# Mixture-of-experts step on one core: order of the tail's scaling and rounding, source of two norm weights, and the block that uses the prefetch regions

**Profile.** The page is one execution under the profiler, slowest core; times in us unless marked ns, Lnnn a source line. Parts: engine busy times, 40 slices in busy tenths (PEclk is TensorE's granted clock), DMA queues, the critical chain, the costliest instruction groups (busy, mean ns, idle before and its releaser), DMA issues.

```text
span 1555.0 us, 38382 instructions
## 1 busy us (share of the span) xinstructions
PE 1498.0 (96%) x16304; PEld 853.0 (55%) x16304; DVE 730.9 (47%) x1619; ACT 242.8 (16%) x443; POOL 104.0 (7%) x136
## 2 busy tenths in 40 slices
PE   8999999999999999999999999999999999999397
PEld 8999999998443334433344334433344333343196
DVE  5357333344445335453354434453344543455474
ACT  5433322232100000000000000000000000001244
POOL 1000000000000000100000000000000000000140
PEclk9999999999999999999999999999999999999699
DMA  7411922353989999999999999999999999999551
GB/s 253 161 55 55 312 83 82 139 196 123 378 330 400 407 409 409 410 396 408 408 410 405 399 406 409 408 391 403 402 403 403 394 401 403 404 401 365 204 183 45
DMA packets 83467, 491.93 MB, mean 316 GB/s; under 512 B 13950, under 2 KB 19174, under 8 KB 30052
## 3 DMA queue, kind: packets, MB, share of 16 engines
q1 hardware_dynamic: 76260, 473.51, 77.7%
q0 software_dynamic: 7056, 17.56, 3.3%
q10 hardware_dynamic: 96, 0.07, 0.0%
HBM read 478.45 MB, written 29.79 MB: 327 GB/s over the span
## 4 chain that ended last, share of the span: by engine, by line
PE 73%; DMA 12%; SPq 5%; DVE 5%; ACT 2%; issue 2%; POOL 0%; POOLq 0%; DVEq 0%; ACTq 0%
PE ps L2257 34%; PE ps L2267 17%; PE ps L1908 9%; DMA raw<-w_up 8%; PE ps L2098 3%; SPq L609 3%; DMA raw<-w_ple_chunks 2%; PE ps L1848 2%; PE ps L1849 2%; PE ps L1850 2%; PE ps L2254 1%; SPq L597 1%; DVE hq L1727 1%; PE ps L1972 1%; ACT S L831 1%
## 5 line engine op out<-in xcount | busy, mean ns | idle before, releaser
L2257 PE MATMUL ps<-raw,xT 128*32 128x512 f32 x6072 | 663.9, 594 | 6.3 <-DMA raw<-w_up 6.3
L2257 PEld LDWEIGHTS ps<-raw,xT 128*32 128x32 f32 x6072 | 191.7, 110 | 461.5 <-issue 417.4
L2267 PE MATMUL ps<-raw,acT 128*32 128x256 f32 x6144 | 338.0, 379 | 2.9 <-DMA raw<-w_down_rows 2.9
L2267 PEld LDWEIGHTS ps<-raw,acT 128*32 128x32 f32 x6144 | 199.7, 110 | 148.5 <-issue 18.6
L1621 DVE TENSOR_SCALAR gl<-ps 128x256 f32<-128x256 f32 x96 | 34.8, 418 | 456.3 <-ACT gl L1004 456.3
L1654 DVE STREAM_TRANSPOSE acT<-arow 32x192 f32<-32x192 f32 x512 | 189.1, 369 | 7.4
L1645 DVE STREAM_TRANSPOSE xT<-xg 32x256 f32<-32x256 f32 x372 | 161.7, 435 | 15.3 <-DMA xg<-m_rows,ius 9.7
L1004 ACT ACTIVATE gl<-ps 128x256 f32<-128x256 f32 x96 | 29.9, 385 | 668.9 <-PE ps L2257 668.9
L1908 PE MATMUL ps<-aTh,wh 128*128 128x272 f32 x512 | 107.3, 291 | 1.5 <-DVE qTl L1312 1.0
L1908 PE MATMUL ps<-aTh,wl 128*128 128x272 f32 x512 | 106.0, 288 | 0.0
L1908 PE MATMUL ps<-aTl,wh 128*128 128x272 f32 x512 | 105.6, 288 | 0.0
(11 more groups left out here) (385 smaller groups left out, 1306.5 us busy)
## 6 DMA issues: line engine op xcount, KB each, us to landing
raw<-w_up SPq DMA_DIRECT2D x253, 1024.0 KB
raw<-w_down_rows SPq DMA_DIRECT2D x128, 1024.0 KB
raw<-w_mix SPq DMA_DIRECT2D x25, 1024.0 KB
y_rows<-c_zero SPq DMA_DIRECT2D x4, 2176.0 KB, 21.4
yk<-y_rows SPq DMA_DIRECT2D x8, 1024.0 KB, 8.3
raw<-w_ple_chunks SPq DMA_DIRECT2D x4, 1024.0 KB, 7.8
ahead<-w_up SPq DMA_DIRECT2D x3, 1024.0 KB, 15.5
xin<-x_prompt SPq DMA_DIRECT2D x4, 512.0 KB, 6.7
```

The source lines that it names most:

```text
L2257: ins = mmul(ps[32 * j:32 * j + 32, b, :], xT[:, k, 32 * g:32 * g + 32], w[:, 512 * q:512 * q + 512], start=False, stop=(k == UPC - 1))
L2267: ins = mmul(ps[32 * j:32 * j + 32, bank + b, 0:LB], a, raw[slot][:, D * (k % 2) + LB * q:D * (k % 2) + LB * q + LB], start=(k == 0), stop ...
```

**Old kernel.**

| what | value |
|---|---|
| median of three runs | 1551.65 us (1550.14 to 1553.39) |
| profiled execution | 1556.83 us, span 1555.0 us |
| TensorE matmul busy | 1498.0 us (96%) |
| VectorE, ScalarE, GpSimd busy | 730.9, 242.8, 104.0 us |
| moved by DMA | 491.93 MB, mean 316 GB/s |
| DMA busy share, 440 to 460 us | 0.73 (274 GB/s) |
| DMA busy share, 460 to 1400 us | 1.01 to 1.02 |
| TensorE idle before the first matmul that reads `yl` | 18.78 us |
| granted TensorE clock, 1452 to 1464, 1464 to 1482, 1482 to 1500 us | 0.54, 0.55, 1.00 |
| landing after issue: `gple`, `gfin` | 26.4 us, 13.4 us |

**Reference program.**

```python
h += mixer(rmsnorm(h))                      # 512 prompt rows and 32 sample rows, D = 1024
logits = m @ w_router + b_router            # m = rmsnorm(h)
top_v, top_i = top_k(logits, 4); gate = softmax(top_v)     # 4 of 32 experts
for each block of rows of one expert e:     # here up to 96 rows
    u = m[rows] @ w_up[e] + b_up[e]         # (1024 x 2048)
    x_glu, x_lin = min(u[0::2], 7), clip(u[1::2], -7, 7)
    y[rows] = (x_glu * sigmoid(1.702 * x_glu) * (x_lin + 1)) @ w_down[e] + b_down[e]
h += sum_k gate_k * y_k
h += sigmoid(rmsnorm(h, g_ple) @ w_ple_gate) * (p @ w_ple)
out = rmsnorm(h, g_final)
```

**Patch.** ScalarE and VectorE scale the rows of block nb-2 ahead of the rounding and splitting of gate chunks 2 and 3. The rounding of chunk 4 moves behind the last block's `yh`, its splitting behind the first tile's `n_low`. VectorE adds tile 0's rows (`add_rows(0)`) behind the last block's `yl`. The norm weights `gple` and `gfin` are read from arrays that hold the row 128 times, in place of a broadcast read. The `ahead` regions hold the first three up chunks of block 20 in place of block 1. Blocks 1 to 19 load all their chunks into `raw`, and block 20 skips three loads where block 2 did. The load of gate chunk 1 follows block 21 in place of block 2. The loops over blocks are split at block 20.

```diff
@@ -67,6 +67,7 @@
 BLK = UPC + DNC
 PEEL = 3
+STASH = 20
 MAXOVER = (T * TOPK - NEXP) // CAP
@@ -581,7 +582,7 @@
             sp.wait_ge(tab_done, 1)
             for l in range(3):
-                sp.dma_start(ahead[l][:], w_up[1, l]).then_inc(ahead_in, 16)
+                sp.dma_start(ahead[l][:], w_up[STASH, l]).then_inc(ahead_in, 16)
@@ -597,11 +598,11 @@
                                  bs_dram[bass.ds(e_cur, 1), j, 0:2 * FF].rearrange("e (q n) -> (e q) n", n=512)).then_inc(bup_in, 16)
                 for l in range(UPC if first else BLK):
-                    if not first and isinstance(i, int) and i == 2 and l < 3:
+                    if not first and isinstance(i, int) and i == STASH and l < 3:
                         continue
                     sp.wait_ge(tiles_done, TB + l + 1 if first else TB + 12 * i - 16 + l + 1)
                     if first:
-                        src = w_up[2, l] if l < 3 else w_up[1, l]
+                        src = w_up[1, l]
                     elif l < UPC:
@@ -610,10 +611,14 @@
             body(1, True)
             body(2, False)
-            sp.dma_start(gate_r[0][:], A["w_ple_chunks"][1]).then_inc(ple_in, 16)
             end = sp.value_load(tabN[0:1, 0:1], min_val=NEXP, max_val=NEXP + MAXOVER)
             nb = sp.value_load(tabN[0:1, 1:2], min_val=NEXP - PEEL, max_val=NEXP + MAXOVER - PEEL) + PEEL
-            with sp.Fori(PEEL, end) as i:
+            with sp.Fori(PEEL, STASH) as i:
+                body(i, False)
+            body(STASH, False)
+            body(STASH + 1, False)
+            sp.dma_start(gate_r[0][:], A["w_ple_chunks"][1]).then_inc(ple_in, 16)
+            with sp.Fori(STASH + 2, end) as i:
                 body(i, False)
@@ -621,7 +626,7 @@
             for g in range(3):
                 sp.dma_start(bd3[NEXP * g:NEXP * g + NEXP].bitcast(F32), bs_dram[:, g % 2, 2 * FF:]).then_inc(bd_in, 16)
-            sp.dma_start(gple[:], A["g_ple"].broadcast_to([P, D])).then_inc(gf_in, 16)
+            sp.dma_start(gple[:], A["g_ple_rows"]).then_inc(gf_in, 16)
             for l in range(DNC):
@@ -645,7 +650,7 @@
             g_final = A["g_final"].rearrange("(a d) -> a d", a=1)
             sp.wait_ge(gsum_done, 1)
-            sp.dma_start(gfin[:], g_final.broadcast_to([P, D])).then_inc(gf4_in, 16)
+            sp.dma_start(gfin[:], A["g_final_rows"]).then_inc(gf4_in, 16)
             sp.wait_ge(y_add, 4)
@@ -1055,20 +1060,20 @@
             nc.scalar.activation(gate3[CAP:P], gside[CAP:P, :, bass.ds(nb - 1, 1)].rearrange("p s b -> p (s b)"), ACT.Copy).then_inc(pick_in, 1)
             silu(nb - 1, TB + 12 * nb - 8)
-            round_ple(2)
-            round_ple(3)
             act.wait_ge(scattered, 16 * nb - 32)
 ...
             act.wait_ge(gs_tr, 1)
             nc.scalar.activation(gT3[:], slot2(3)[0:3 * NEXP, 0:T], ACT.Copy).then_inc(gs_ev, 1)
-            round_ple(4)
+            round_ple(2)
+            round_ple(3)
             act.wait_ge(tiles_done, TB + 12 * nb)
 ...
             act.wait_ge(yn_done, 1)
             nc.scalar.activation(yh[0:CAP, 3 * LB:], yn[0:CAP], ACT.Copy).then_inc(yh_done, 1)
+            round_ple(4)
@@ -1704,11 +1709,10 @@
             swiglu(nb - 1)
             turn_act(acT2, nb - 1)
-            split_ple(2)
             dve.wait_ge(scattered, 16 * nb - 32)
             side_rows(nb - 2, TB + 12 * nb - 4)
+            split_ple(2)
             split_ple(3)
-            split_ple(4)
             added = [0]
@@ -1727,7 +1731,6 @@
                     added[0] += 1
-            add_rows(0)
             dve.wait_ge(tiles_done, TB + 12 * nb)
@@ -1743,6 +1746,7 @@
             dve.wait_ge(yh_done, 3)
             nc.vector.tensor_tensor(yl[0:CAP, 3 * LB:], yn[0:CAP], yh[0:CAP, 3 * LB:].bitcast(F32), ALU.subtract).then_inc(yl_done, 1)
+            add_rows(0)
@@ -1788,6 +1792,7 @@
             h_rows(0)
             n_low(0)
+            split_ple(4)
             add_rows(1)
@@ -2311,19 +2316,18 @@
             slot_rows(range(NT))
-            def body(i, first):
+            def body(i, first, late=False):
+                stash = isinstance(i, int) and i == STASH
                 for l in range(UPC):
-                    if not first:
-                        pe.wait_ge(landed[l], 16 * (used[l] - lead[l]) + 16 * i + 16)
-                    elif l < 3:
+                    if stash and l < 3:
                         pe.wait_ge(ahead_in, 48)
                     else:
-                        pe.wait_ge(landed[l], 16 * used[l] + 32)
+                        pe.wait_ge(landed[l], 16 * (used[l] - (lead[l] if late else 0)) + 16 * i + 16)
                     if l == 0:
 ...
                         pe.wait_ge(lin_done, SETS * i)
                         pe.wait_ge(xh_done, i + 1)
-                    up_chunk(l, xT1 if first else xT, ahead[l] if first and l < 3 else raw[l])
+                    up_chunk(l, xT1 if first else xT, ahead[l] if stash and l < 3 else raw[l])
                 pe.wait_ge(ah_done, i)
@@ -2338,8 +2342,11 @@
             end = pe.value_load(tabN[0:1, 0:1], min_val=NEXP, max_val=NEXP + MAXOVER)
             nb = pe.value_load(tabN[0:1, 1:2], min_val=NEXP - PEEL, max_val=NEXP + MAXOVER - PEEL) + PEEL
-            with pe.Fori(PEEL, end) as i:
+            with pe.Fori(PEEL, STASH) as i:
                 body(i, False)
+            body(STASH, False)
+            with pe.Fori(STASH + 1, end) as i:
+                body(i, False, True)
@@ -2490,6 +2497,8 @@
     arrays["w_down_rows"] = np.ascontiguousarray(
         a["w_down"][0].reshape(NEXP, DNC, 2, P, D).transpose(0, 1, 3, 2, 4).reshape(NEXP, DNC, P, CH))
+    arrays["g_ple_rows"] = np.ascontiguousarray(np.tile(a["g_ple"].reshape(1, D), (P, 1)))
+    arrays["g_final_rows"] = np.ascontiguousarray(np.tile(a["g_final"].reshape(1, D), (P, 1)))
     arrays["g_mix_rows"] = np.ascontiguousarray(np.tile(a["g_mix"], (P, 1)))
```

**After the run.** Faster: a run takes 0.93% less time than it did.

The changed kernel takes 1537.34 us (median of four runs, 1536.21 to 1538.35) against 1551.62 us before: ratio 0.9907, 95% interval 0.989 to 0.9924, that is 14.3 us less.

A forecast was written before the change was run, and what follows sets the result against it. The prediction took one chain to bound the tail, and weight transfers falling slowly behind to count in the expert stage. Its sum was 1551.65 - 12.3 - 4.4 = about 1535 us, range 1528 to 1543.

The forecast's parts named there:

- The tail's gain: Tail: hidden rows start 13.8 us earlier, at about 1463.6; net 12.3 us after the moved split's cost.
- the arrival of chunk 3: Tail: gate chunk 3 is rounded by 1453.1 and split by 1455.4; the rounding then sets the end.
- The price of the moved split: Tail: chunk 4's split, 2.25 us, moves in front of tile 1's adds and costs perhaps 1.5 us.
- The prefetch: Expert stage: ahead chunks credited at block 20 use capacity idle before; 5 us gained, less 0.6 us, net 4.4.
- a further loop entry: Expert stage: one more loop entry costs 0.6 us, taken off the 5 us.
- 5.4 us of dry queue: Around block 2, 440 to 460 us: queues ran partly dry at share 0.73, some 5.4 us lost before the change.
- The replicated weights: Norm weights: replicated rows move as many bytes, so they were given nothing.
- The rival of a slower kernel: Transfers late from block 1, 13 us over 19 blocks; scatter returns most of tail; about 1556 us; slower: chance 0.04.
- both priced terms: Tail and expert stage: 12.3 us net and 4.4 us net taken off 1551.65 us.

**Why the prediction was right.**

**The main cause.** The kernel is faster because the next-to-last block's rows are scaled, scattered and read back while the gate's weights still arrive, in place of behind them. With the order of ScalarE and VectorE put back, and the rest of the change kept, the time went back to 1550.03 us (ratio 0.9979 to before, 0.9907 with the whole change), and the distance from the end of that block's products to the first hidden row went from 27.86 us back to 40.71, exactly that of the kernel before. The order is worth about 11 of the 14.3 us by the timed runs, 10.3 by the traces of before and after (12.85 gained, 2.54 given back). Over all traces, two with the old order and three with the new one, the tail from those products to the end takes 117.5 to 118.4 us and 108.0 to 109.0 us, that is 8.5 to 10.3 less.

**The tail's gain: right, and 1 us too large.** The prediction put the hidden rows 13.8 us earlier, on the reckoning that the scattered rows stop setting the end and that the rounding of gate chunk 3 (the third of the four pieces of the gate's weight) then does. Both are so: VectorE's adds follow the last block's low halves without a wait, and chunk 3 sets those. The gain was 12.85 us. The term that was off is the arrival of chunk 3, taken from the kernel before at 14.6 us behind the products (1451.22 less 1436.65); it became 15.5 (1443.97 less 1428.46).

**The price of the moved split: too small.** The splitting of chunk 4 ahead of tile 1's adds (tile 1 is the second group of 128 tokens) was priced at 1.5 us; 2.54 us were given back behind the first hidden row, and 3.2 and 3.5 us in the two other traces with the whole order. TensorE's transposes of tile 1 start 13.77 us after the first hidden row before (1491.13 less 1477.36) and 16.51 after the change (1472.83 less 1456.32), 2.7 us later; from there to the end it takes 63.9 and 63.7 us. So all that is given back lies in this stretch. The chain that ended last runs there through the split, 3.18 us, and tile 1's adds, where the prediction had 2.25 us for the split: it now runs beside GpSimd's pair sums, which start at 1460.25 us. Tile 1's two adds run beside them too and take 4.75 us; before, when GpSimd came to rest at 1483.80, they took 2.67:

```profile
1483.55 2.67 DVE L1727 TENSOR_TENSOR hq<-hq,yk 128x1024 f32<-128x1024 f32 x2
```

Taking the split out of that place doesn't return the loss, though. With chunk 4 and tile 0's adds where they were before, the tail behind the first hidden row took 80.59 us, against 80.18 with the whole change. In that run TensorE is the later one: the transposes of tile 1 start 15.26 us after the first hidden row, behind gate matmuls that ran at a granted clock of 0.50 until 1467, and tile 2's two adds take 6.12 us where they took 4.55 before.

**The prefetch: right in kind, too large in the stage where it was expected.** The prediction gave it 5 us, less 0.6 for a further loop entry, for loading block 20's first chunks ahead in place of block 1's. Between the start of block 20 and the end of the products of block 30 the trace shows 3.4 us; with the prefetch put back to block 1 alone, this part became 2.7 us longer and the time 2.6 us longer by the ratios to before (0.9924 and 0.9907), whose intervals overlap. A change clear of the noise shows with the order put back and the prefetch kept at block 20: that kernel is 3.3 us faster than the one before (1.4 to 5.3). The transfers fall behind TensorE slowly. TensorE needs 31.99 us for a block while its weights are there, and 32.9 us once it waits for them. Before, the waits began in block 23, and with the credit of three chunks at block 20 they begin in block 26: three blocks at 0.9 us (in the other runs they begin in block 24 with the early credit, and in blocks 26 and 27 with the late one). The prediction took what the transfers regain early (5.4 us of dry queue) nearly whole as time of TensorE; why the waits come only about three blocks later isn't shown. Not forecast at all was block 0, which takes 26.54 us in place of 30.23, without the wait of 2.07 us for a weight chunk that stands in the trace before; with the prefetch put back it took 28.04, with a wait of 1.57. If this belongs to the change, the prefetch is worth more than the 3.4 us. The loop entry cost nothing: TensorE's blocks 20 and 21 start 31.98 and 31.99 us after the blocks before them, as the others do.

**The replicated weights: right.** The norm weights read from replicated rows were given nothing. With the broadcast reads put back the ratio to before was 0.9897 (0.9907 with the whole change, inside its interval), and the gate chunks came at the same distance to a hundredth of a microsecond. The Trainium skill says, in DMA: Bandwidth & Descriptors, section Rules for kernel authors, that the size of a transfer's outermost dimension decides over how many of the 16 engines it spreads, so that a leading broadcast of fewer than 16 copies is confined. Here there are 128 copies, and the trace agrees: 25.7 us to landing with the broadcast, 25.9 without.

**The rival of a slower kernel** needed waits for weights in the early blocks. None came: block 1 to block 20 takes 608.36 us, 608.39 before, and TensorE shows no wait for weights in it. The scatter in the midst of the weights did slow down: from its start to the issue of tile 0's loads it takes 7.5 us (1439.07 less 1431.56), before 4.8 (1462.64 less 1457.89). It gave nothing back, since VectorE's adds didn't wait for those loads.

Still open is how the tail's gain divides between the earlier scaling and the later moves. By the traces it is 6.2 to 7.0 and 2.3 to 3.3 us; the timed ratios, 0.991 with the earlier scaling alone and 0.9907 with all moves, don't tell them apart. By the traces of before and after both priced terms came out smaller than forecast, the tail with 10.3 us for 12.3 and the prefetch with 3.4 for 4.4; the forecast of about 1535 us lay 2.3 us under the 1537.34 measured.

**What to carry to other kernels.**

Where an in-order engine waits for a transfer, look at what stands behind that wait in its program: here the scaling of rows, with a scatter and a read-back hanging on it, stood ready for 16 us behind the landing of weights that were needed much later. The stream here was a little slower than its consumer, and a prefetch credit did more where the lead was nearly used up (block 20) than at the start, where the queues ran partly dry; its worth in the blocks was the number of blocks by which the waits began later, times the wait of a block. Compare stages and not spans when the profiled execution is not near its median, and look into each stage before calling its difference spread.

**What the runs showed of the hardware that was not expected.**

Shorter idle times of TensorE did not bring its full clock back sooner, counted from the first hidden row. Before, TensorE sat idle for 18.78 us ahead of the matmuls of the last block's low halves at 1476.43, then worked with breaks of 0.7 us at most, and had the full clock again within the slice from 1480 us (2.6 us after the first hidden row). The windows of TensorE, before; columns are length, busy time and matmuls, granted clock, DMA share, GB/s:

```profile
1478.00:1480.00 2.00, 2.00 (x6) 0.50 1.01 393
1480.00:1482.00 2.00, 1.30 (x10) 0.96 1.01 416
```

After, its idle times were 3.81, 3.56 and 3.26 us. The clock stood at 0.50 from 1448, rose to 0.93 at 1454 to 1458 while TensorE was nearly idle, and was back at 0.50 in the slice from 1458, when TensorE took up work again with the transposes of tile 0; the full level came back in the slice from 1464, 7.7 us after the first hidden row. 0.50 is the 1.2 GHz level, 1.00 the 2.4 GHz level. The same windows, after:

```profile
1452.00:1454.00 2.00, 2.00 (x6) 0.50 1.03 420
1454.00:1456.00 2.00, 0.62 (x2) 0.93 0.92 369
1456.00:1458.00 2.00, 0.12 (x1) 0.93 0.64 184
1458.00:1460.00 2.00, 1.85 (x8) 0.50 0.97 385
...
1462.00:1464.00 2.00, 2.00 (x11) 0.50 1.04 420
1464.00:1466.00 2.00, 2.00 (x17) 0.87 0.83 209
```

VectorE's operations with two inputs in SBUF take longer while GpSimd adds, those with one input in PSUM don't. In the timeline of VectorE after, beside GpSimd's sums from 1460.25 to 1467.04 and from 1468.42 to 1475.02, and later with GpSimd at rest (from 1487):

```profile
1461.51 3.27 DVE L1698 TENSOR_TENSOR gate_l<-raw,gate_h 128x2048 fp32r<-128x2048 f32 x1
1464.70 4.75 DVE L1731 TENSOR_TENSOR hq<-hq,yk 128x1024 f32<-128x1024 f32 x2
1469.48 1.22 DVE L1766 TENSOR_TENSOR hq<-ps,hq 128x1024 f32<-128x1024 f32 x1
1470.74 2.04 DVE L1771 TENSOR_TENSOR xnb<-hq,gple 128x1024 f32<-128x1024 f32 x1
...
1494.46 1.22 DVE L1766 TENSOR_TENSOR hq<-ps,hq 128x1024 f32<-128x1024 f32 x1
1495.72 1.23 DVE L1771 TENSOR_TENSOR xnb<-hq,gple 128x1024 f32<-128x1024 f32 x1
```

The same multiply takes 2.04 us beside GpSimd and 1.23 alone, the split 3.27 in place of 2.3. By GpSimd's spans, which are rough, the two engines take turns: GpSimd's adds end at 1462.6, 1467.04 and 1471.7 us, and the VectorE operation that had started beside each ends 2.2 us (the split), 1.1 us (the first of the two adds) and 1.1 us (the multiply) later, about its length alone. GpSimd's second add, from 1462.59, shows the same from the other side: it takes 4.45 us where the one ahead of it took 2.4, and ends 2.3 us after the split.

```profile
1462.59 4.45 POOL L748 TENSOR_TENSOR yk<-yk 128x1024 f32<-128x1024 f32 x1
```

The Trainium skill states this in GPSIMD Engine Reference, section Key points: GpSimd shares its SBUF interfaces with VectorE and contends with instructions that have two SBUF inputs. The trace agrees, and the add with a PSUM input stays at 1.22 us in both places.
